# A decoder block that starts from host-arranged pieces of x transposed and of its first weights

**Profile.** One profiled execution on the slowest core, in us unless ns is written; L12 is line 12 of the kernel. 1 busy time (PEld: TensorE's weight loads), 2 busy tenths in 40 slices (PEclk: granted clock), 3 DMA queues, 4 the chain that ended last, 5 costly groups with the idle time before them and its releaser, 6 DMA issues.

```text
span 416.9 us, 5490 instructions
## 1 busy us (share of the span) xinstructions
PE 407.8 (98%) x2136; PEld 347.9 (83%) x2136; DVE 268.7 (64%) x282; ACT 207.8 (50%) x263; POOL 45.2 (11%) x32
## 2 busy tenths in 40 slices
PE   7999999999999999999999999999999999999993
PEld 6888888888788888888888888888888888888882
DVE  2776855565669779567588589555566566555515
ACT  5763535433556555495444465444444444444414
POOL 0064220000004314110240000000000000000001
PEclk9999999999999999999999999999999999999999
DMA  8996866566633352755336558755555566650002
GB/s 263 357 349 230 287 205 203 201 203 201 201 102 101 119 184 102 261 194 202 102 101 223 181 169 278 256 182 180 180 186 192 192 201 201 201 200 1 0 1 101
DMA packets 52321, 76.02 MB, mean 182 GB/s; under 512 B 1328, under 2 KB 38480, under 8 KB 52304
## 3 DMA queue, kind: packets, MB, share of 16 engines
q1 hardware_dynamic: 52144, 75.71, 55.0%
q10 hardware_dynamic: 160, 0.07, 0.1%
HBM read 74.73 MB, written 1.05 MB: 182 GB/s over the span
## 4 chain that ended last, share of the span: by engine, by line
PE 96%; DMA 1%; issue 1%; DVE 0%; ACT 0%; POOLq 0%; POOL 0%; DVEq 0%
PE pair L979 34%; PE pair L1011 18%; PE pair L982 17%; PE heads L1214 11%; PE work L1214 5%; PE retv L1214 5%; DMA nat_b<-x_dram 1%; PE heads L1080 1%; PE work L1099 1%; PE heads L1088 1%; PE work L1106 0%; PE retv L1127 0%; PE retv L1117 0%; PE retv L1118 0%; PE retv L1119 0%
## 5 line engine op out<-in xcount | busy, mean ns | idle before, releaser
L625 DVE TENSOR_TENSOR w_lo<-w_raw,w_hi 128x2048 fp32r<-128x2048 f32 x65 | 153.4, 2364 | 44.7 <-ACT w_hi L387 44.7
L387 ACT CAST w_hi<-w_raw 128x2048 fp32r<-128x2048 f32 x65 | 123.8, 1912 | 22.9 <-PE pair L1011 22.1
L979 PE MATMUL pair<-act_b,w_hi 128*128 128x512 f32 x320 | 80.5, 392 | 0.0
L979 PE MATMUL pair<-act_a,w_hi 128*128 128x512 f32 x256 | 71.4, 402 | 0.0
L1011 PE MATMUL pair<-w_hi,act_a 128*128 128x512 f32 x224 | 69.9, 390 | 0.0
L979 PEld LDWEIGHTS pair<-act_b,w_hi 128*128 128x128 f32 x320 | 58.1, 188 | 10.8
L979 PEld LDWEIGHTS pair<-act_a,w_hi 128*128 128x128 f32 x256 | 46.9, 189 | 10.5 <-issue 1.3
L1011 PEld LDWEIGHTS pair<-w_hi,act_a 128*128 128x128 f32 x224 | 42.1, 188 | 8.9
L982 PEld LDWEIGHTS pair<-act_b,w_lo 128*128 128x128 f32 x320 | 44.2, 190 | 3.5
L982 PE MATMUL pair<-act_b,w_lo 128*128 128x256 f32 x320 | 45.2, 282 | 0.0
L1011 PE MATMUL pair<-w_lo,act_a 128*128 128x512 f32 x112 | 43.6, 389 | 0.0
(11 more groups left out here) (137 smaller groups left out, 416.1 us busy)
## 6 DMA issues: line engine op xcount, KB each, us to landing
w_raw<-w_in_dram SPq DMA_DIRECT2D x24, 1024.0 KB, 5.1
w_raw<-w_up_dram SPq DMA_DIRECT2D x16, 1024.0 KB, 5.5
w_raw<-w_down_dram SPq DMA_DIRECT2D x16, 1024.0 KB, 4.9
w_raw<-w_ret_o_dram SPq DMA_DIRECT2D x4, 1024.0 KB, 4.9
w_raw<-w_out_dram SPq DMA_DIRECT2D x4, 1024.0 KB, 5.0
w_raw<-w_in_dram SPq DMA_DIRECT2D x4, 512.0 KB, 8.1
w_raw<-w_moba_o_dram SPq DMA_DIRECT2D x2, 1024.0 KB, 5.0
nat_b<-x_dram SPq DMA_DIRECT2D x2, 512.0 KB, 5.7
```

What stands on the lines that cost most here:

```text
L387: nc.scalar.copy(w_hi[:, slot, :], w_raw[:, slot, :]).then_inc(hi_made, 1)
L625: nc.vector.tensor_tensor(w_lo[:, slot, :], w_raw[:, slot, :], w_hi[:, slot, :].bitcast(F32), ALU.subtract).then_inc(lo_made, 1)
L979: nc.tensor.matmul(into[:, :], view_hi[:, k, col:col + P], moving[:, k, :, :], start=(k == 0), stop=False)
```

**Starting point.**

| what | before |
|---|---|
| time, median of 3 | 416.94 us (416.92 to 417.7) |
| the profiled execution: its own time | 418.5 us |
| its span | 416.9 us |
| TensorE busy | 407.8 us (98%) |
| VectorE busy | 268.7 us (64%) |
| ScalarE busy | 207.8 us (50%) |
| GpSimd busy | 45.2 us (11%) |
| chain that ended last | TensorE 96%, transfers 1%, issue 1% |
| GB/s in the first three of 40 slices (10.4 us each) | 263, 357, 349 |
| mean GB/s over the span | 182 |

**Reference program.**

```python
for layer in range(DEPTH):                      # DEPTH 1, x is 256 x 1024, float32
    h = rms_norm(x, norm1_g[layer])
    z = h @ w_in[layer]                         # 1024 x 6656
    rq, rk, rv, rg, mq, mk, mv, gr, gm = jnp.split(z, SPLIT_IDX, axis=-1)
    ret = retention(to_heads(rq, RET_HEADS), to_heads(rk, RET_HEADS), to_heads(rv, RET_HEADS))
    ret = from_heads(group_rms(ret)) * jax.nn.silu(rg)
    y_ret = ret @ w_ret_o[layer]
    mo = moba_attention(to_heads(mq, MOBA_HEADS), to_heads(mk, MOBA_HEADS), to_heads(mv, MOBA_HEADS))
    y_moba = from_heads(mo) @ w_moba_o[layer]
    bg_r, bg_m = jnp.split(b_gate[layer], 2)
    merged = jax.nn.sigmoid(gr + bg_r) * y_ret + jax.nn.sigmoid(gm + bg_m) * y_moba
    x = x + merged @ w_out[layer]
    h2 = rms_norm(x, norm2_g[layer])
    x = x + jnp.square(jax.nn.relu(h2 @ w_up[layer])) @ w_down[layer]
return rms_norm(x, normf_g)
```

**Modification.** The host now passes all weights as one array in the order and shape of the units, each unit 8 KB contiguous on each partition, and a second array `start` of four pieces of 512 KB: each has two tiles of x^T and a quarter of unit 0, 4 KB contiguous on each partition. Norm and bias columns come ready made in one small transfer, which ScalarE's queue issues first; SyncE's queue and ScalarE's share pieces 0 and 1. TensorE no longer transposes x or the columns ahead of unit 0, and its warm-up has 14 matmuls in place of 7. In units 0 to 2 it does a quarter's hi products before that quarter's lo products. x in row order is loaded behind unit 3 and squared by ScalarE behind the upper part of unit 3; the row of factors is made behind unit 5, and GpSimd scales in place where before it read a buffer of its own (`branch`).

```diff
-WARM_UP = 7
-WARM_GAP = 3
+WARM_UP = 14
 FIRST_UNITS = 3
+PIECE = 1024
...
+def start_pieces(x, first):
+
+
+    import numpy as np
+
+    xt = x[0].T.reshape(KD, P, T).transpose(1, 0, 2).reshape(P, 4, 2 * T)
+    return np.concatenate([xt, first.reshape(P, 4, QUARTER)], axis=2).transpose(1, 0, 2)
...
         def x_first(k):
-            if k < 4:
-                return bank[k][:, 0:T]
-            return pair[1][:, k % 2, (k - 4) // 2 * T:(k - 4) // 2 * T + T]
+            a = k // 2 * PIECE + k % 2 * T
+            return staged[:, a:a + T]
+
+        def first_raw(q):
+            a = q * PIECE + 2 * T
+            return staged[:, a:a + QUARTER]
+
+        def piece_there(eng, q):
+
+            if q < 3:
+                eng.wait_ge(piece_loaded[q], 32 if q < 2 else 16)
+            else:
+                eng.wait_ge(w_loaded[0], 16)
+
+        def piece(eng, q, a, b, landed):
+            first, last = q * PIECE, (q + 1) * PIECE
+            eng.dma_start(staged[a:b, first:last], start[q, a:b, :]).then_inc(landed, 16)
...
-                sp.dma_start(view(w_raw, slot), source).then_inc(w_loaded[slot], 16)
...
+                source = weights[:, bass.ds(SLOTS * rnd + slot, 1), :]
+                sp.dma_start(w_raw[:, slot:slot + 1, :], source).then_inc(w_loaded[slot], 16)
+
+            piece(sp, 0, 0, P // 2, piece_loaded[0])
+            piece(sp, 1, 0, P // 2, piece_loaded[1])
+            piece(sp, 2, 0, P, piece_loaded[2])
+            piece(sp, 3, 0, P, w_loaded[0])
+            for n in range(2):
+                part = slice(n * UNIT // 2, (n + 1) * UNIT // 2)
+                sp.dma_start(w_raw[:, 1:2, part], weights[:, 1:2, part]).then_inc(w_loaded[1] if n else second_half, 16)
+            load(2, 0)
+            load(3, 0)
+            sp.dma_start(nat_b[:, :, :], x_v).then_inc(x_loaded, 16)
+            sp.dma_start(ident[:, :], consts[:, 0:P]).then_inc(ident_loaded, 16)
+            load(*unit(SLOTS))
...
             def scaled(o, into):
 
                 pool.wait_ge(out_read, o + 1)
-                nc.gpsimd.tensor_tensor(into, branch[:, :, :], factors, ALU.mult).then_inc(scaled_made, 1)
+                nc.gpsimd.tensor_tensor(into, into, factors, ALU.mult).then_inc(scaled_made, 1)
...
-            act.dma_start(ident[:, :], consts[:, 0:P]).then_inc(ident_loaded, 16)
-
-            act.dma_start(g1_rows, norm1_g.rearrange("a (k p) -> (a k) p", p=P)).then_inc(g1_loaded, 16)
...
-            x_squares(0)
-            for kind, k in START_ORDER:
-                if kind == "w":
-                    hi_quarter(0, k)
-                    continue
-                if k == 0:
-                    act.wait_ge(cols_made, 1)
-                act.wait_ge(xt_made, k + 1 if k < 4 else KD)
-                if k >= 6:
-                    act.wait_ge(xt_lo, k - 1)
...
+            act.dma_start(cols[:, :], col_rows).then_inc(cols_loaded, 16)
+            piece(act, 0, P // 2, P, piece_loaded[0])
+            piece(act, 1, P // 2, P, piece_loaded[1])
...
+            def hi_quarter(u, q):
+                if u and (q == 0 or q == 2):
+                    act.wait_ge(second_half if u == 1 and q == 0 else w_loaded[u], 16)
+                source = w_raw[:, u, quarter(u, q)] if u else first_raw(q)
+                nc.scalar.copy(w_hi[:, u, quarter(u, q)], source).then_inc(hi_made if q == 3 else first_hi, 1)
+
+            for q in range(4):
+                piece_there(act, q)
+                if q:
+                    x_hi(2 * q)
+                hi_quarter(0, q)
+                if q == 0:
+                    act.wait_ge(cols_loaded, 16)
+                x_hi(2 * q + 1)
             for q in range(4):
                 hi_quarter(1, q)
             make_side(O_QK)
-            x_squares(1)
...
+                if u == 1:
+                    x_squares()
...
             def branch_out(o, s):
 
-                if s:
-                    dve.wait_ge(scaled_made, s)
-                add_side(o, s, o % 2, branch[:, :, :])
+                into = qk[:, 2 * o:2 * o + 2, :] if o < O_NAT else gates[:, 2 * (o - O_GATE):2 * (o - O_GATE) + 2, :]
+                add_side(o, s, o % 2, into)
...
+            def x_lo(k):
+                if k:
+                    dve.wait_ge(xt_hi, k)
                 nc.vector.scalar_tensor_tensor(out=act_a[:, k, 1, :], in0=x_first(k),
                                                scalar=cols[:, k:k + 1], in1=act_a[:, k, 0, :].bitcast(F32),
                                                op0=ALU.mult, op1=ALU.subtract).then_inc(xt_lo, 1)
+
+            dve.wait_ge(cols_loaded, 16)
+            piece_there(dve, 0)
+            nc.vector.tensor_scalar(act_a[:, 0, 0, :], x_first(0), cols[:, 0:1], None, ALU.mult).then_inc(x0_hi, 1)
+            dve.wait_ge(x0_hi, 1)
+            for q in range(4):
+                x_lo(2 * q)
+                lo_quarter(0, q)
+                x_lo(2 * q + 1)
...
+                if u == 3:
+                    x_means()
+                if u == 6:
+                    dve.wait_ge(row_t, 1)
+                    nc.vector.tensor_copy(rstd_row[:, :], heads[:, 0, 0:T]).then_inc(row_made, 1)
                 for v in prepared(u):
                     make_lo(*unit(v))
+                if u == 4:
+                    diagonals()
...
-            pe.wait_ge(ident_loaded, 16)
-
-            def x_turn(n):
-
-                pe.wait_ge(x_loaded[n], 16)
-                for k in range(4 * n, 4 * n + 4):
-                    for t in range(2):
-                        ins = nc.tensor.transpose(x_first(k)[:, t * P:(t + 1) * P],
-                                                  nat_b[:, t, k * P:(k + 1) * P], ident[:, :])
-                    ins.then_inc(xt_made, 1)
-
-            x_turn(0)
-            pe.wait_ge(g1_loaded, 16)
-            nc.tensor.transpose(pair[0][:, 1, 0:8], g1_rows, ident[0:8, 0:8]).then_inc(cols_t, 1)
-            for i in range(WARM_GAP):
-                nc.tensor.matmul(pair[0][:, 0, 0:P], ones[:, :], ones[:, :], start=True, stop=True)
-
             def factors_row():
 
                 pe.wait_ge(diag_made, 2)
-                pe.wait_ge(xt_lo, KD)
                 nc.tensor.matmul(heads[:, 0, 0:T], ones[:, :], diag, start=True, stop=True).then_inc(row_t, 1)
 
 
+            def first_unit(u):
+
+                output_free(O_QK + u)
+                hi, lo = wide(w_hi, u), wide(w_lo, u)
+                for q in range(4):
+                    pe.wait_ge(hi_made if q == 3 else first_hi, part_count(u, q))
+                    for k in (2 * q, 2 * q + 1):
+                        if u == 0:
+                            pe.wait_ge(xt_lo, k + 1)
+                        for n in range(2):
+                            nc.tensor.matmul(pair[u % 2][:, n, :], hi[:, k, n * P:(n + 1) * P], act_a[:, k, :, :],
+                                             start=(k == 0), stop=False)
+                    pe.wait_ge(lo_made if q == 3 else first_lo, part_count(u, q))
+                    for k in (2 * q, 2 * q + 1):
+                        for n in range(2):
+                            ins = nc.tensor.matmul(pair[u % 2][:, n, 0:T], lo[:, k, n * P:(n + 1) * P],
+                                                   act_a[:, k, 0, :], start=False, stop=(k == KD - 1))
+                ins.then_inc(units_used, 1)
+
             for u in range(FIRST_UNITS):
-                output_free(O_QK + u)
-                for k in range(KD):
-                    if k % 2 == 0:
-                        pe.wait_ge(lo_made if k == 6 else first_lo, part_count(u, k // 2))
-                    for n in range(2):
-                        ins = half_wide(u, act_a, u % 2, n, (xt_lo, 0, 1) if u == 0 else None, [k])
-                    if u == 0 and k == 0:
-                        x_turn(1)
-                ins.then_inc(units_used, 1)
-                if u == 1:
-                    factors_row()
+                first_unit(u)
             for u in range(FIRST_UNITS, U_NAT):
                 o = O_QK + u
                 output_free(o)
                 wide_unit(*unit(u), act_a, o % 2)
+                if u == 5:
+                    factors_row()
```

More of the change, by code:

```diff
@@ L27 @@
 QUARTER = UNIT // 4
-START_ORDER = (("w", 0), ("x", 0), ("x", 1), ("w", 1), ("x", 2), ("x", 3), ("x", 4), ("w", 2), ("x", 5),
-               ("w", 3), ("x", 6), ("x", 7))
 U_QK, U_NAT, U_GATE, U_RET, U_MOBA, U_OUT, U_MLP, U_END = 0, 8, 18, 26, 30, 32, 36, 68
@@ L68, in constants, with weight_units, rows_of, hybrid_block @@
     return out
-def hybrid_block(nc, x, norm1_g, w_in, b_gate, w_ret_o, w_moba_o, w_out, norm2_g, w_up, w_down,
-                 normf_g, consts, out):
+def weight_units(w_in, w_ret_o, w_moba_o, w_out, w_up, w_down):
+    import numpy as np
+    def rows_of(w):
+        return w[0].reshape(-1, P, w.shape[-1]).transpose(1, 0, 2)
+    w_in, w_ret_o, w_moba_o, w_out, w_up, w_down = map(rows_of, (w_in, w_ret_o, w_moba_o, w_out, w_up, w_down))
+    units = []
```

(152 more changed lines are left out.)

6 lines of the change are left out of this document (removed).

**Outcome.** New time over old: 0.9964, so close to no change.

| what | before | after |
|---|---|---|
| time, median | 417.06 us (22 runs, 416.88 to 417.85) | 415.61 us (22 runs, 415.06 to 417.6) |
| ratio to before | | 0.9964, 95% interval 0.9958 to 0.9969 |
| the profiled execution: its time, its span | 418.5 us, 416.9 us | 415.06 us, 413.2 us |
| TensorE busy | 407.8 us | 404.9 us |

The change makes the kernel faster by 1.45 us (0.36%), not by the 4.1 us of the prediction, and 415.61 us lies above the range.

What follows compares the result with a forecast made beforehand. TensorE, busy 98% of the span, was taken to set the time, with the change acting on the head: 416.9 us, less 4.5 us for unit 0's earlier end, plus 0.4 us given back, is 412.8 us, range 411.5 to 414.6.

Steps and rivals of the forecast that it cites:

- let the first piece land at 5.4 us: Head: piece 0, holding all that unit 0's first quarter needs, arrives at 5.4 us, as the first transfer before did.
- VectorE's steps alone set the pace: Unit 0: after 0.4 us for the first upper part, VectorE needs 1.5 us per piece; four pieces end at 11.8 us.
- the wait for later pieces: Head, behind the first piece: no time in the sum for pieces landing late; VectorE paces all four.
- the ways to 418 us: Slower side, chance 0.04: late first pieces, warm-up slow until 7.8 us, clock falling in unit 0, late x holding units 3 and 4.
- the forecast 12.6 us: End of unit 0: its last products at about 12.6 us, 4.5 us earlier than before.
- unit 0's end of before, 17.15 us: Baseline from the first trace of before: unit 0 ends at 17.15 us, 0.21 us before the side copy.
- The term for what is given back: Unit 3 waits for output 1's copy-out, delayed by ScalarE squaring the late x: 0 to 1 us, 0.4 us in the sum.
- VectorE's steps of a piece: Unit 0's head: 0.47 + 0.69 + 0.47 us per piece, 0.1 us less for overlap, so 1.5 us.
- a warm-up of 28 passes: TensorE's start: 28 passes of 0.24 us, 6.7 us at the slow rate, ending near 6.7 us and holding back little.
- the GpSimd work moved later and the contiguous weights: Behind the head: GpSimd's later scaling and contiguous weights move nothing on the path.
- The 4.6 us of nearly steady work: TensorE's warm-up: the rate should rise during it, as before it had by 12.1 us after 4.6 us of such work.

**Why the prediction was wrong: the direction held, the size did not.**

The prediction saw that the time is set by TensorE behind unit 0 (the first of the weight units), so that the whole gain is how much earlier unit 0 ends. It let unit 0 end 4.5 us earlier, took 0.4 us back, and forecast 412.8 us. The kernel went from 417.06 to 415.61 us, 1.45 us faster.

- **The main cause of the shortfall is how pieces 0 and 1 are transferred.** The first four transfers ("pieces") each bring two of eight tiles of x^T and a quarter of unit 0, and the change cuts the first two into partitions 0 to 63 on SyncE's queue and 64 to 127 on ScalarE's. The prediction let the first piece land at 5.4 us, as the first transfer before had, and from there on let VectorE's steps alone set the pace (1.5 us for each piece); the wait for later pieces it put at nothing in its sum, though it named late first pieces among the ways to 418 us. That step failed. Piece 0 did come at 5.5 us, but piece 1 not until 7.78 us, ScalarE waited 1.24 us for it, and unit 0 ended at about 13.8 us, not at 12.6 us, even in the fastest of 22 executions. With both pieces whole, on SyncE's queue alone, piece 1 came at 5.54 us, unit 0 ended at about 12.6 us, and the kernel took 413.85 us. The division thus costs 1.76 us, more than the change gains as it stands.
- **That unit 0 then ended at the forecast 12.6 us is in part luck.** Piece 0 was there at 4.19 us, 1.2 us earlier than the prediction let it, and VectorE wasn't the pace: TensorE ran from 6.88 us, the end of the warm-up, to 12.56 us without a wait, 1.4 us a quarter at full rate.
- **Either half of the division is enough for the loss.** With the same halves by partitions all on one queue, the head moved 229 GB/s from 4 to 7 us, as with two queues, where whole pieces moved 381, and the kernel took 415.44 us. With halves by columns on two queues it moved 375 GB/s, but the later pieces on the other queue overtook piece 1, which came at 7.92 us: 415.75 us. In this run the queues moved 219 and 213 packets from 4 to 7 us, in the changed kernel 106 and 110. The Trainium skill (SBUF — State Buffer, section on the DMA port swizzle) says that partitions 0 to 63 reach 8 of 16 ports, about 218 GB/s, and that two concurrent transfers, one to each half, move only 6% more than one. The 229 GB/s, on one queue and on two, lie 5% above that figure and are far below the 381 of whole pieces. The Trainium skill (DMA: Bandwidth & Descriptors, section on queues, rings and completion order) says that each DMA engine takes turns between queues packet by packet. The almost equal packet counts agree.
- **The second miss is the baseline.** The prediction took unit 0's end of before, 17.15 us, from an execution of 418.5 us, and subtracted the gain from the median of 416.94 us. In that execution TensorE was at half rate until 12.09 us. In a second trace of the same kernel full rate came at about 9.7 us, the second round of transposes took 1.03 us in place of 1.78, and the copy that reads unit 0's result (the side copy) came at 16.17 us in place of 17.36. Less its start, both executions have the same time left, 401.14 and 401.19 us, which puts the side copy of a median execution at 15.9 us. So about 1.45 us of the forecast gain had never been in the median. The gap of 1.6 us between the profiled execution and the median stood in the table of before.
- **The term for what is given back, 0.4 us, was nil.** ScalarE did square x late, from 20.34 us, but output 1 was read out by 24.5 us (add at 23.83 us, 0.69 us long) and unit 3, which needs its buffer, started at 25.06 us, behind unit 2 without a wait. The row of factors cost the same turn of TensorE behind unit 5 as it had behind unit 1 (0.60 and 0.59 us).
- **The sum closes to about 0.1 us.** 412.8 us, less the 0.4 us that were not given back, plus the 1.56 us by which the traced execution lay above the 416.94 us, is 413.96 us, within the range of the prediction; the kernel with whole pieces took 413.85 us. With the 1.76 us of the division it would be 415.7 us; 415.61 us was measured. The 0.1 us left is less than the scatter of the time behind the side copy (400.95 to 401.40 us in eight traces). Without the division the baseline error alone would not have put the time above the range.
- **What was right:** VectorE's steps of a piece (0.48, 0.69, 0.48 us); a warm-up of 28 passes that ends near 7 us, as the rate rises before its end (6.21 us long, where 28 passes at the first rate would be 6.7); and that the GpSimd work moved later and the contiguous weights touch nothing on the path: from the first side copy to the eighth it is 39.57 us before and 39.59 after. The 4.6 us of nearly steady work that the prediction read ahead of the full rate were no measure for it: full rate came 2.4 us earlier in the second trace of that kernel, and the 28 passes took 5.59 to 6.21 us in four traces.
- **Where the gain comes from.** The longer warm-up has a small part in it at most. The kernel before with a warm-up of 9 matmuls had full rate from 5.5 us, still waited 1.72 us for VectorE's part of x, and took 417.0 us. The changed kernel with 7 matmuls in place of 14 took 415.94 us, 0.33 us more. The rest comes with the new order of the data, in two places of the traces: the first product is at 7.03 us, right behind the warm-up, not at 9.2 us, as x arrives already transposed and in one transfer with its weights, and the second round of transposes (1.03 us at full rate) is gone. How much each of these gives no run separates: the transposes, ScalarE's squares of x and the weights' landing at 7.33 us (in the run with 9 matmuls) all left the head at once.

**What to carry to other kernels.**

Transfers that the first work waits for go out whole, over all partitions, in the order of their use and on one queue: here transfers over half the partitions moved 229 GB/s where whole ones moved 381, and a second queue let bytes wanted later overtake the ones that were waited for. Before a row's time is subtracted from a median, set the profiled execution's own time beside that median: 1.6 us between them was as large as the whole effect, and the trace of after lay 0.55 us to the other side of its median. Where the rest of a kernel is one engine's unbroken work, find the row that marks the end of the head; here the time less that row's start stayed within 0.45 us over eight traces, and with it a trace can be set beside a median.

**What the runs showed of the hardware that was not expected.**

- TensorE's full rate comes at a different time from one execution of the same kernel to the next: 9.7 and 12.1 us in two traces of the kernel before, after the same warm-up (3.36 and 3.35 us) and nearly the same idle time (1.11 and 1.15 us). The granted clock reads 1.00 (the level of 2.4 GHz) in every window of the head, also where the transposes take 1.78 us in place of 1.03; only durations tell. The Trainium skill (TensorE: Matmul & The Clock Gate, section on the HAM clock gate) says that in a row of back-to-back matmuls the point of the rise varies from run to run by 0.5 us either way. These two traces, which have idle time between the warm-up and the transposes, agree that it varies, and differ by 2.4 us.
- Halves by partitions moved 229 GB/s at a DMA share of 1.01 to 1.05, so the busy share of the DMA engines doesn't show that they moved 0.6 of what whole pieces did (381 GB/s at 0.98).
- In the kernel with whole pieces, piece 0 was there at 4.19 us, yet the first product started at 6.88 us, behind the warm-up of 14 matmuls, which the profile shows as 28 passes (1.06 to 7.12 us). Whether a shorter one would now give more was not tried.
